# A two-layer mixer network in fp32 on one core: small operations in other orders and on other engines

## What was changed

- Opening: PE turns feature 1 ahead of the first quarter, feature 2 in it and feature 3 behind quarter 1's own start; ACT and DVE alternate one feature and one split.
- A: at one place the eviction of a chunk stands ahead of the split on DVE; `pe_a_out` waits for the two halves' results one at a time, bank by bank.
- B: the scores of head pairs 0 and 1 stand behind the first of their four quarters. The gate: ACT writes exp(-g) with the table that is loaded anyway, DVE adds 1, takes the reciprocal, and a step later multiplies by g.
- AB: `gu` moves from POOL to ACT, sixteen operations of 128x128; a row operation moves behind quarter 5 and `pe_gsum` behind quarter 7 on PE. `pe_gsum` also adds -1e30 at later tokens by one product more for each of its two banks, and POOL's multiplication of the scores goes. `eps_q` moves from DVE to ACT, `kd` ahead of the split.
- C: the scale goes from q to k, on ACT (`act_c_k_scaled`, in steps 7 and 11); `pe_c_diag` waits for that and for the SiLU; a DVE operation on the diagonal comes a little earlier in its steps.

```diff
@@ pe_x_turns, pe_a_first, act_start (dve_start alike)
         pe_warm(3)
+        pe_na_feature(1)
...
             if b == 0:
-                pe_na_feature(1)
+                pe_na_feature(2)
...
-        act_hi()
-        act_feature("na", 1, NA)
-        act_hi()
-        act_feature("na", 2, NA)
-        act_feature("na", 3, NA)
-        act_hi()
+        for kk in range(1, 4):
+            act_feature("na", kk, NA)
+            act_hi()
@@ dve_a_quarter, pe_a_out
-        dve_lo()
+        if n != 3:
+            dve_lo()
         if n % 4 == 3 and n < 12:
             dve_token_half("A", 3 + n // 4, a_chunk(3 + n // 4), 0, "na")
+        if n == 3:
+            dve_lo()
...
-        free = [[(act, "A.mixT", DA_HEADS - 1), (dve, "A.out", DA_HEADS - 1)]] if c else by_bank(a_evicted(7))
+        free = [[(act, "A.mixT", DA_HEADS - 1)], [(dve, "A.out", DA_HEADS - 1)]] if c else by_bank(a_evicted(7))
@@ act_b_gate, and two new functions on DVE
-        act.q.preload_act_table_set("silu_and_others")
-        act.q.activation(b_gates(6), b_gates(6), ACT.Silu).then_inc(act.done, act.mark("B.gate", 0))
-        act.q.preload_act_table_set("natural_log_exp_and_others")
+        act.q.activation(by_t[:, B_PARTS[0], :], b_gates(6), ACT.Exp, scale=-1.0).then_inc(act.done, act.mark("B.gate", 0))
...
+    def dve_b_first_gate():
+
+        part = by_t[:, B_PARTS[0], :]
+        dve.wait_ge(act, "B.gate", 0)
+        dve.q.tensor_scalar(part, part, 1.0, None, ALU.add).then_inc(dve.done, dve.mark("B.gate_one"))
+        dve.wait_ge(dve, "B.gate_one")
+        dve.q.reciprocal(part, part).then_inc(dve.done, dve.mark("B.gate_inv"))
+
+    def dve_b_first_silu():
+        dve.wait_ge(dve, "B.gate_inv")
+        dve.q.tensor_tensor(b_gates(6), b_gates(6), by_t[:, B_PARTS[0], :], ALU.mult).then_inc(
+            dve.done, dve.mark("B.gate"))
@@ pe_b, dve_b
-            pe_b_scores(step)
             for n in b_quarters(step):
                 pe_b_quarter(n)
+                if n == 4 * step:
+                    for ready in b_evicted(1) + b_evicted(3):
+                        pe.wait_ge(*ready)
+                    pe_b_scores(step)
...
-            if step == 7:
+            if step == 6:
+                dve_b_first_gate()
+            elif step == 7:
+                dve_b_first_silu()
                 dve_b_gated(0)
@@ AB
+    def act_gu():
+        act.wait_ge(dve, "AB.gate_lo")
+        for part in range(2):
+            for h in range(4):
+                for t in range(ST):
+                    last = act.q.activation(gu[:, part, h, t], c_("upper"), ACT.Copy, scale=gate_parts[:, part, t, h:h + 1])
+        last.then_inc(act.done, act.mark("AB.gu"))
...
-        pe.wait_ge(pool, "AB.gu", 1)
+        pe.wait_ge(act, "AB.gu")
...
-                          part == 0, part == 1)
+                          part == 0, False, True)
+            last = mm(psum[:, 6 + i, :], unit_r[:, :], late_r[:, :].unsqueeze(1).broadcast_to([P, 4, P]), False, True, True)
...
-        dve_eps_q()
-        dve_lo()
-        dve_eps_q_tokens()
         dve_kd()
+        dve_lo()
         dve_level0()
@@ C
+    def act_c_k_scaled(g):
+        act.wait_ge(dve, "C.gate", g)
+        for h in range(4 * g, 4 * g + 4):
+            last = act.q.activation(ck[:, h, :], ck[:, h, :], ACT.Copy, scale=q_scale[:, h:h + 1])
+        last.then_inc(act.done, act.mark("C.ks", g))
...
-        dve.q.tensor_tensor(cq[:, hs, :], cq[:, hs, :], q_scale[:, hs].unsqueeze(2).broadcast_to([P, 4, S]),
-                            ALU.mult).then_inc(dve.done, dve.mark("C.q", g))
...
-        pe.wait_ge(dve, "C.q", g)
-        pe.wait_ge(dve, "C.k", g)
+        pe.wait_ge(act, "C.silu", g)
+        pe.wait_ge(act, "C.ks", g)
...
+            elif s in (7, 11):
+                act_c_k_scaled(s // 4 - 1)
```

More of the change, by code:

```diff
@@ L775, in dve_start @@
         dve_first_lo(1)
-        dve_lo()
-        dve_feature("na", 1, NA)
-        dve_lo()
-        dve_feature("na", 2, NA)
-        dve_feature("na", 3, NA)
-        dve_lo()
+        for kk in range(1, 4):
+            dve_feature("na", kk, NA)
+            dve_lo()
         dve_lo()
@@ L787, in pool_start @@
         pool.q.memset(eps4, 4 * EPS)
+        pool.q.memset(eps_q_bias, P * EPS * EPS)
         pool.q.memset(eps64, DA_DIM * EPS).then_inc(pool.done, pool.mark("eps"))
@@ L1119, in pe_a @@
         for i in range(1, 4):
-            pe_quarter("A", 0, i, "tokens", u_t, "na", 0, A_BEFORE[0], between=pe_a_turns if i == 1 else None)
+            pe_quarter("A", 0, i, "tokens", u_t, "na", 0, A_BEFORE[0], between=(lambda: pe_na_feature(3)) if i == 1 else None)
         pe_chunk("A", 1, "tokens", u_t, "na", a_pair(1), A_BEFORE[1])
@@ L1518, in build @@
     B_PARTS = (slice(0, 4), slice(4, 6), slice(6, 8))
+    def dve_b_first_gate():
[8 more added lines that the diff above has]
+            dve.done, dve.mark("B.gate"))
     def dve_b_gated(part):
         tiles = B_PARTS[part]
-        dve.wait_ge(act, "B.gate", part)
+        if part:
+            dve.wait_ge(act, "B.gate", part)
+        else:
+            dve.wait_ge(dve, "B.gate")
         dve.wait_ge(dve, "B.out", tiles.stop - 1)
@@ L1577, in pe_b @@
                     pe_rms_row("nb", 2, (dve, "Ao", "x", 0))
-        for step in b_evicted(1) + b_evicted(3) + [(dve, "nb2", "lo", 3)]:
-            pe.wait_ge(*step)
+        pe.wait_ge(dve, "nb2", "lo", 3)
         for step in range(2):
-            pe_b_scores(step)
             for n in b_quarters(step):
                 pe_b_quarter(n)
+                if n == 4 * step:
+                    for ready in b_evicted(1) + b_evicted(3):
+                        pe.wait_ge(*ready)
+                    pe_b_scores(step)
         for step in range(2, HP + 1):
@@ L1720, in build @@
     gu = over_scr("gu", 0, 2, 4, ST, P)
-    after_r = over_scr("after_r", 3072, P)
+    after_r, unit_r, late_r = (over_scr(n, 3072 + i * P, P) for i, n in enumerate(("after_r", "unit_r", "late_r")))
     gate_parts = tiny(2, ST, 4)
@@ L1996, in pe_ss_tokens @@
     def pe_ss_tokens(c, bank):
-        pe.wait_ge(*((dve, "AB.eps_row") if c else (act, "AB.ln_ss")))
+        pe.wait_ge(act, "AB.eps_row" if c else "AB.ln_ss")
         for t in range(ST):
@@ L2009, in act_after @@
     def act_after():
+        act.q.activation(unit_r[:, :], ident, ACT.Copy)
+        act.q.activation(late_r[:, :], c_("after"), ACT.Copy, scale=NEG)
         act.q.activation(after_r[:, :], c_("after"), ACT.Copy).then_inc(act.done, act.mark("AB.after"))
@@ L2134, in dve_kd, with act_eps_q, act_eps_q_tokens @@
         last.then_inc(dve.done, dve.mark("AB.kd"))
[L2136 to L2144, removed]
+    def act_eps_q():
+        act.wait_ge(pe, "AB.ss", Q_)
+        act.q.activation(ss_row, psum[:, 4, S:2 * S], ACT.Identity, scale=P * EPS, bias=eps_q_bias).then_inc(
+            act.done, act.mark("AB.eps_row"))
+    def act_eps_q_tokens():
+        act.wait_ge(pe, "AB.ss_tok", Q_)
+        act.q.activation(eps_q, ss_tokens(4), ACT.Copy).then_inc(act.done, act.mark("AB.eps_q"))
     halves = (slice(0, HB), slice(HB, P))
@@ L2167, in pe_cm_t @@
         for q in range(2):
-            pe.wait_ge(dve, *(("AB.kd",) if q else ("AB.eps_q",)))
+            pe.wait_ge(*((dve, "AB.kd") if q else (act, "AB.eps_q")))
             for j in range(4):
@@ L2395, in dve_g_sums @@
         dve.wait_ge(dve, "sum", "G", t)
-        dve.wait_ge(dve, "AB.eps_q")
+        dve.wait_ge(act, "AB.eps_q")
         dve.q.scalar_tensor_tensor(sums, sums, 1.0 / P, eps_q[:, t, :], ALU.mult, ALU.add).then_inc(
@@ L2545, in pe_ab @@
         quarter(4)
+        quarter(5)
         pe_a_rows()
-        quarter(5)
         quarter(6)
+        quarter(7)
         pe_gsum()
-        quarter(7)
         quarter(8)
@@ L2638, in act_ab @@
         act_hi()
+        act_gu()
         act_conv_silu(K_)
@@ L2655, in act_ab @@
         act_hi()
+        act_eps_q()
         act_tap3(V_)
+        act_eps_q_tokens()
         act_hi()
@@ L2763, in dve_ab @@
         dve_attn()
-        dve_eps_q()
+        dve_kd()
         dve_lo()
-        dve_eps_q_tokens()
-        dve_kd()
         dve_level0()
@@ L2833, in pool_ab @@
         pool.q.wait_ge(in_const, 16)
[L2834 to L2839, removed]
         pool_cm(0)
@@ L2849, in pool_ab @@
         pool_xt()
[L2850 to L2854, removed]
     mix_gained = view(scr, 4096, ST, D)
@@ L3657, in dve_c @@
                 dve_c_q(s // 4 - 3)
+            if s in (14, 19):
+                dve_c_diag(s // 19)
             if 14 <= s <= 20:
```

10 lines of the change are left out of this document (1 added, 9 removed).

## What the kernel has to compute

```python
x = diff_layer(x)                  # A: differential attention, 8 heads, out = _rms(o) * silu(g) @ w_out
k, v = shared_kv(x)                # B: keys and values that come from x
x = sb_layer(x, k, v)              # B: stick-breaking attention, 16 heads
...                                # AB: a mixer of an mLSTM half and a gated-delta half, then a feed-forward block
...                                # C: HGRN2, gated linear attention, then a feed-forward block

def _sb_layer(x, k, v, norm_g, w_in, w_out):
    proj = _rms(x, norm_g) @ w_in
    q, g = jnp.split(proj, [SB_W], axis=-1)
    o = _stick_breaking(q.reshape(b, s, SB_HEADS, SB_HEAD_DIM), k, v)
    o = o.reshape(b, s, SB_W) * jax.nn.silu(g)
    return x + o @ w_out
```

## Where the time went without the edit

| | us |
|---|---|
| median of the three executions (969.75 to 970.51) | 969.85 |
| the profiled execution | 970.12 |
| its span in the profile | 968.7 |
| PE busy | 949.9 |
| DVE busy | 764.9 |
| ACT busy | 619.3 |
| POOL busy | 42.5 |

### Its profile

One profiled execution on the slowest core, in us unless ns is written; L12 is line 12 of the kernel. 1 busy time (PEld: TensorE's weight loads), 2 busy tenths in 40 slices (PEclk: granted clock), 3 DMA queues, 4 the chain that ended last, 5 costly groups with the idle time before them and its releaser, 6 DMA issues.

```text
span 968.7 us, 16860 instructions
## 1 busy us (share of the span) xinstructions
PE 949.9 (98%) x6820; PEld 818.8 (85%) x6820; DVE 764.9 (79%) x1202; ACT 619.3 (64%) x1003; POOL 42.5 (4%) x39
## 2 busy tenths in 40 slices
PE   8999999999999999999999999999999999999997
PEld 7878889979889887887888888899788888888886
DVE  4887678556767888677998888877976689888887
ACT  6666776347856755567766666666447686666665
POOL 0000000000001052000000000003100000000000
PEclk9999999999999999999999999999999999999999
DMA  9734455553253433334666655555535556556651
GB/s 335 240 128 146 138 163 156 194 158 114 87 175 110 153 115 105 109 131 153 185 201 184 191 194 196 182 178 161 152 115 149 161 168 190 190 190 193 196 192 48
DMA packets 44653, 158.04 MB, mean 163 GB/s; under 512 B 4896, under 2 KB 6432, under 8 KB 44576
## 3 DMA queue, kind: packets, MB, share of 16 engines
q1 hardware_dynamic: 43568, 154.29, 50.3%
q0 software_dynamic: 576, 2.10, 0.7%
q10 hardware_dynamic: 432, 0.59, 0.2%
HBM read 155.91 MB, written 1.05 MB: 162 GB/s over the span
## 4 chain that ended last, share of the span: by engine, by line
PE 81%; DVE 9%; ACT 7%; issue 1%; DMA 0%; ACTq 0%; DVEq 0%
PE psum L395 79%; DVE w_lo L381 3%; PE psum L404 2%; ACT w_hi L372 2%; DVE feat L1947 1%; ACT u_hi L608 1%; DVE u_lo L619 1%; DMA raw<-in_pieces 0%; ACT normed L535 0%; ACT L2617 0%; DVE scr L3323 0%; DVE scr L3187 0%; ACT feat L1934 0%; DVE x_res L3200 0%; DVE scr L570 0%
## 5 line engine op out<-in xcount | busy, mean ns | idle before, releaser
L381 DVE TENSOR_TENSOR w_lo<-raw,w_hi 128x1024 fp32r<-128x1024 f32 x287 | 352.8, 1232 | 96.5 <-ACT w_hi L372 93.1
L372 ACT ACTIVATE w_hi<-raw 128x1024 fp32r<-128x1024 f32 x287 | 301.8, 1055 | 162.8 <-PE psum L395 161.9
L395 PE MATMUL psum<-u_both,w_hi 128*128 128x512 f32 x704 | 178.2, 394 | 0.9 <-DVE u_both L599 0.6
L395 PE MATMUL psum<-w_hi,u_hi 128*128 128x512 f32 x400 | 162.0, 405 | 3.7 <-DVE w_lo L381 1.4
L395 PE MATMUL psum<-w_hi,u_lo 128*128 128x512 f32 x400 | 156.3, 391 | 0.0
L395 PE MATMUL psum<-w_lo,u_hi 128*128 128x512 f32 x400 | 156.1, 390 | 0.0
L395 PEld LDWEIGHTS psum<-u_both,w_hi 128*128 128x128 f32 x704 | 128.0, 188 | 27.8 <-DVE w_lo L381 1.7
L395 PE MATMUL psum<-u_hi,w_hi 128*128 128x256 f32 x448 | 129.4, 289 | 1.7 <-DVE w_lo L381 1.1
L395 PE MATMUL psum<-u_lo,w_hi 128*128 128x256 f32 x448 | 126.7, 283 | 0.0
L395 PE MATMUL psum<-u_hi,w_lo 128*128 128x256 f32 x448 | 126.6, 283 | 0.0
L395 PEld LDWEIGHTS psum<-u_both,w_lo 128*128 128x128 f32 x704 | 96.5, 190 | 7.3
(11 more groups left out here) (326 smaller groups left out, 1167.9 us busy)
## 6 DMA issues: line engine op xcount, KB each, us to landing
raw<-in_pieces SPq DMA_DIRECT2D x287, 512.0 KB, 3.7
post_gain<-in_norm_gains POOLq DMA_DIRECT2D x4, 512.0 KB, 4.7
x_res<-in_x SPq DMA_DIRECT2D x4, 256.0 KB, 5.6
const<-in_table SPq DMA_DIRECT2D x1, 928.0 KB, 7.1
out_x<-x_res SPq DMA_DIRECT2D x1, 512.0 KB, 2.6
cols<-in_cols SPq DMA_DIRECT2D x1, 384.0 KB, 8.0
raw<-in_pieces ACTq DMA_DIRECT2D x1, 256.0 KB, 4.7
raw<-in_pieces SPq DMA_DIRECT2D x1, 256.0 KB, 4.4
```

What stands on the lines that cost most here:

```text
L372: act.q.activation(w_hi[i % SPLIT][:, :], raw[i % RAW][:, :], ACT.Copy).then_inc(act.done, act.mark("hi", i))
L381: dve.q.tensor_tensor(w_lo[i % SPLIT][:, :], raw[i % RAW][:, :], w_hi[i % SPLIT][:, :].bitcast(F32), ALU.subtract).then_inc(dve.done, dve. ...
L395: return pe.q.matmul(o, lhs, rhs, start=start, stop=stop, **kw)
```

## Measured

Run time stayed within half a per cent, up by 0.38%.

The changed kernel takes 973.87 us (median of six, 971.51 to 975.53), the kernel before 970.12 (six, 969.75 to 970.51): ratio 1.0038, 95% interval 1.0028 to 1.0047. That is slower by 0.4%. The forecast was 972.4 and slower; the profiled execution took 975.31 us against 970.12.

What follows compares the result with a forecast made beforehand. PE was taken to bound the kernel, busy 949.9 of 968.7 us. Terms -1.4 - 0.35 + 0 - 0.95 + 5.6 - 0.4 + 0.1 = +2.6 gave 972.45 us from the median; range 965.5 to 975.5.

Steps and rivals of the forecast that it cites:

- the largest term: B's gate: removes a PE wait of 1.24 us but lengthens DVE's queue by a slow reciprocal; +5.6 us net.
- AB: Around gu: PE's wait at 319.09 goes, gu on ACT comes late, later waits shrink; net -0.4 us, between -1.5 and +0.8.
- C: Waits at the first diagonal go (1.9 us), k's scaling on ACT delays a split (+1.7 to +2.0); net +0.1, -0.9 to +0.7.
- Opening: Kernel start: feature 1's turns fit PE's idle time and early waits go; -1.4 us, or -0.9 if later turns come late.
- A: Eviction ahead of a split gains 0.35 us; waiting by halves at the output gains 0, with -0.68 as the other end.
- first scores: In B, scores placed behind a quarter find their input ready instead of waiting 0.80 us for DVE; -0.95 us.
- The reciprocal: DVE's 128x1024 reciprocal at B's gate, priced at 8.6 us from a slope of 8.25 ns a number between small rows.
- The end of 6.8: Lower price in us for the gate's reciprocal, from the small rows of 172 and 198 ns; gives +3.8 us there.
- The rival with 1.2 us: The gate's reciprocal costs as much as an ordinary DVE pass: -1.24 us there, 965.6 us in all; chance 0.16.
- What the reciprocal does: At B's gate it delays DVE's softplus terms: PE idles 5.4 us before pair 6's sum, 1.3 before pair 7's; +5.6 us.
- The clock: Rival: PE's clock falls in the idle time at B's gate, +2.9 us on top, 975.3 us; chance 0.10.
- The waits come back: Late splits behind gu, k's scaling and in the opening: ends +0.8, +0.7, -0.9 together, 974.3 us; inside the forecast's 0.66.

Runs made afterwards that it cites:

- the run in which the clock stayed up: The changed kernel with 13 products with zeros ahead of PE's wait for the softplus terms of pair 6: 972.31 us, ratio 1.0024.
- all three parts undone: The changed kernel with the old gate of B, gu on POOL with its two PE moves undone, and the scale on q: 965.27 us, ratio 0.9954.
- the best version: The changed kernel with the gate by exp, log, exp on ACT, gu's sum one quarter later, k's scaling behind the next split: 964.34 us, ratio 0.9938.
- the products at the start: 13 one-column products added at PE's start, to the changed kernel (978.17 us, ratio 1.0084) and to the best version (967.20 us, 0.9974).

## Review

### Why the prediction was right, and where its steps were off

The direction and the largest term were forecast, and the median rose by 3.75 us where 2.6 was forecast. But the sum was made for the profiled execution, and there the loss is 5.2, twice the forecast. That the two lie as near as they do is partly luck: the gate was priced 1.1 too high, with a reciprocal 2.05 too long and a clock that was left out, and AB and C were 2.7 and 1.3 too low.

- *Opening, A, first scores*: -1.4, -0.35 and -0.95 forecast, -1.71, -0.36 and -1.0 measured. At A's output the forecast that the gain is given back held: PE is 2.11 us ahead at 119.74 and 2.07 at 146.54.
- *The reciprocal*: 8.6 us forecast, 6.55 measured. The step that failed is the slope from the earlier trace rows: two sizes at which the fixed price still covers all. The end of 6.8, from the row of 198, was nearer by luck. The estimate of 8.5 us from the Trainium skill's repeat count ("VectorE: DVE Perf Modes", "First, the fixed hardware budget") is too high as well; the runs decide. The rival with 1.2 us is out.
- *What the reciprocal does*: right. With 6.55 in place of 8.6 the same chain gives +3.55 and an idle time of 3.35 at pair 6; measured are 3.28 us there, +3.3 in the run in which the clock stayed up and +3.6 for the gate alone in the old kernel. The idle time of 1.3 at pair 7 came as 1.23 with the clock up, and not at all in the changed kernel, where PE was slower.
- *The clock*: a rival with 0.10, said mostly to hide. It is real. At the gate it did hide in five traces of seven, where it cost 0.2 us; in two, the changed kernel's among them, it cost 1.2 to 1.4, about half the rival's 2.9. At gu, where the forecast did not look for it, it made the sum's products 1.2 us longer. The forecast looked for it only in an idle time of 5 us; here it fell at every idle time of 3.0 and 3.3 us. The Trainium skill ("TensorE: Matmul & The Clock Gate", Part 1) puts the throttled state as the default that activity releases, and these rows agree.
- *AB*: -0.4 forecast, +2.3 measured, outside its range. The step that failed is the term of +1.0 for gu, which came out at +3.5: the split ahead of gu ended 0.6 us later than I worked out (it waits until PE has used quarter 6, and moving the row operation brought that 0.2 us forward and not 0.7, since PE now waits 0.24 us for a split where it had stood), the sixteen operations took 4.77 and not 4.3, and the six products took 2.73 and not 1.36, 1.2 of it by the low clock. The rest, -1.2, was as forecast (-1.4).
- *C*: +0.1 forecast, +1.4 measured, outside its range. The new wait of 1.5 was forecast (1.7 to 2.0). Two steps failed: the gain of 1.9 at the first diagonal came out at 1.1 (of its three waits those of 0.72 and 0.50 went, the third stayed), and the stalls without a releaser (1.25 us of idle time against 0.42 before, 1.0 by the starts) were not in the sum.
- *The waits come back*: with the terms as stated the three ends give 974.75, not 974.3, and so lie outside the forecast's own range. AB and C did come out beyond these ends, the opening did not.
- *The spread*: the runs of the changed kernel lie over 4 us. Those without the two 3 us waits (all three parts undone) lie within 0.4. That the return of the clock makes a part of the spread fits both: the traces show different returns, and where the waits are there, the runs with the lower mean clock take longer (with q scaled 970.86 at 0.997 and 973.86 at 0.993, the gate alone 973.16 at 0.998 and 976.39 at 0.994). But the best version, without these waits too, lies over 2 us (962.36 to 964.43), and with the products at the start over 4.6 with no lower clock in its longest runs; on one chip the kernel before itself lies over 2.9 (969.42 to 972.27). So there is more to it, and that stays open.

### What to carry to other kernels

An operation that looks small by its line of code is to be priced by a row of its own size; from small rows no slope can be read until the price has left its floor. On a kernel where one engine is 98% busy, ask of each moved operation which split or product stands behind it in the same queue, and when that one is needed: all three losses here began with one operation in front of work that PE needed next, and the waits for two of them went when a call was moved behind one more quarter or split. An idle time of 3 us on PE cost more than itself here, by 0.2 to 1.4 us of low clock.

### What was not expected of the hardware

- A reciprocal on DVE takes 6.25 ns a number from 32 numbers a partition on, the same on the three inputs tried; 6.5 us for 128x1024, where an addition takes 0.7 and a product of two tensors 1.2.
- PE's clock fell to its lower level after each wait of 3.0 to 3.3 us, 13 times in nine traces, between 1.9 and 4.8 us after PE had stopped; six times PE was already at work again. In the changed kernel it fell 2.1 us after PE stopped at the gate and stayed low for 6.8 us, 5.6 of them with PE at work.
- Bursts of small products on PE (128x32 and 128x16) stopped for 0.1 to 0.7 us with no wait for an engine, each time at the same place of a block of 256 instructions and 1.2 to 1.5 us after a 16 KB packet of the instruction queue had landed.
